# A decode sample's block choice on 32 partitions, put between the first head's maxima, with the clearing on GpSimd

**Trace summary.** How to read it: one execution, slowest core, us unless ns; L and a number is a source line. 1 busy time by engine, 2 the same in 40 slices (tenths; PEclk the granted TensorE clock), 3 DMA queues, 4 the chain that set the end, 5 groups by cost and what they waited for, 6 DMA issues and landing times.

```text
span 3672.0 us, 60016 instructions; the slowest of 8 cores (3656.0 to 3672.0 us)
## 1 busy us (share of the span) xinstructions
PE 3234.7 (88%) x22848; PEld 1962.7 (53%) x22848; DVE 1687.2 (46%) x3461; ACT 681.8 (19%) x1151; POOL 375.5 (10%) x538
## 2 busy tenths in 40 slices
PE   0999979788888889999999999994199999999994
PEld 0444434344455555666666666662156666666662
DVE  1666644766666552333333333347943333333334
ACT  0222221033334344310010000111131010010111
POOL 0000000032222221000000000000000100001000
PEclk9999989899999999999999999996599999999997
DMA  9788866233333326443544435442034544545445
GB/s 185 175 194 184 182 151 156 46 71 78 67 67 67 73 50 159 70 71 64 82 69 73 77 65 83 73 64 39 14 61 67 83 77 64 86 69 81 78 65 104
DMA packets 138192, 328.95 MB, mean 90 GB/s; under 512 B 49072, under 2 KB 66228, under 8 KB 128440
## 3 DMA queue, kind: packets, MB, share of 16 engines
q0 software_dynamic: 64224, 226.52, 37.6%
q1 hardware_dynamic: 73688, 98.60, 9.1%
HBM read 505.10 MB, written 33.88 MB: 147 GB/s over the span
## 4 chain that ended last, share of the span: by engine, by line
PE 82%; DVE 8%; issue 3%; DMA 3%; SPq 2%; ACT 1%; another core or an unknown queue 0%; DVEq 0%; ACTq 0%; POOL 0%; POOLq 0%
PE ps L682 54%; PE ps L386 5%; PE ps L372 5%; PE ps L563 4%; PE ps L547 2%; PE ps L614 2%; SPq L1569 2%; PE ps L580 2%; PE ps L581 2%; PE ps L425 2%; DVE big L1149 1%; DVE big L1444 1%; DMA v_own<-big 1%; DMA y_smp<-big 1%; PE ps L356 1%
## 5 line engine op out<-in xcount | busy, mean ns | idle before, releaser
L682 PE MATMUL ps<-big 128*128 128x354 bf16 (+2 forms) x13440 | 1999.3, 311 | 20.4 <-DVE big L1406 12.6
L682 PEld LDWEIGHTS ps<-big 128*128 128x128 bf16 x13440 | 1306.5, 97 | 713.0 <-issue 24.2
L1365 DVE TENSOR_TENSOR big<-ps,big 128x354 f32<-128x354 f32 (+2 forms) x432 | 225.4, 522 | 482.2 <-PE ps L682 481.9
L931 ACT ACTIVATE big<-big 128x354 f32<-128x354 f32 (+2 forms) x264 | 130.1, 494 | 1573.8 <-DVE big L1400 1157.2
L1149 DVE TENSOR_REDUCE big<-ps 128x2 f32<-128x512 f32 (+1 forms) x424 | 275.2, 668 | 169.9 <-PE ps L547 119.6
L1400 DVE TENSOR_TENSOR big<-ps,big 128x354 f32<-128x354 f32 (+2 forms) x264 | 137.6, 521 | 450.6 <-PE ps L682 425.9
L372 PE MATMUL ps<-big 128*128 128x512 bf16 x1024 | 239.7, 388 | 89.5 <-DVE big L956 89.5
L1403 DVE TENSOR_TENSOR big<-ps,big 128x354 f32<-128x354 f32 (+2 forms) x264 | 137.5, 521 | 350.9 <-PE ps L682 350.9
L871 ACT ACTIVATE big<-ps 128x512 bf16<-128x512 f32 (+5 forms) x400 | 223.4, 565 | 318.0 <-PE ps L581 230.8
L563 PE MATMUL ps<-big 128*128 128x512 bf16 (+1 forms) x1152 | 252.6, 318 | 28.5 <-DVE big L1177 16.4
L386 PE MATMUL ps<-big 128*128 128x512 bf16 x1024 | 234.4, 382 | 0.0
(11 more groups left out here) (238 smaller groups left out, 2095.6 us busy)
## 6 DMA issues: line engine op xcount, KB each, us to landing
big<-w_gate POOLq DMA_DIRECT2D x88, 512.0 KB, 5.4
big<-w_up POOLq DMA_DIRECT2D x88, 512.0 KB, 5.3
big<-w_down POOLq DMA_DIRECT2D x128, 352.0 KB, 4.7
big<-x_pc SPq DMA_DIRECT2D x32, 1024.0 KB
big<-w_cv POOLq DMA_DIRECT2D x24, 512.0 KB, 7.0
big<-x_res SPq DMA_DIRECT2D x16, 531.0 KB, 9.7
kt_scr<-big SPq DMA_DIRECT2D x64, 128.0 KB
v_scr<-big SPq DMA_DIRECT2D x64, 128.0 KB
```

The source lines that it names most:

```text
L682: ins = PE.matmul(PS[b][:, 0:n], wt[:, ch, :], rhs(ch)[:, c0:c0 + n], start=(ch == 0), stop=(ch == nch - 1))
L1365: ins = V.tensor_tensor(to, PS[banks[t]][:, 0:nn], to, ALU.add)
```

**Starting point.**

| what | value |
|---|---|
| median of the runs | 3665.1 us (lowest 3662.43) |
| the profiled execution's own time, its span | 3673.08 us, 3672.0 us |
| PE, DVE, ACT, POOL busy, share of the span | 88%, 46%, 19%, 10% |
| stretch 680 to 728 us: PE busy, DVE busy, granted clock | 27.70 us, 39.32 us, 0.72 |
| stretch 800 to 850 us: PE busy, DVE busy, granted clock | 44.55 us, 29.45 us, 1.00 |

**Task.**

```python
k_mean = jnp.mean(kb.astype(jnp.float32), axis=2)
gate = jnp.einsum('bqhd,bnhd->bhqn', qc.astype(jnp.float32), k_mean)
gate = jnp.where(blk[None, :] < own[:, None], gate, NEG_INF)
_, top = lax.top_k(gate, n_sel)
idx = jnp.concatenate([top.astype(jnp.int32), own_b.astype(jnp.int32)], axis=-1)
kg = kb[b_idx, idx, :, h_idx, :]
vg = vb[b_idx, idx, :, h_idx, :]
logits = jnp.einsum('bqhd,bhqsjd->bhqsj', qc, kg).astype(jnp.float32) * scale
```

**Change tried.** The sample's mean-key scores are laid out with one row for each pair of head and query. To get them from one accumulation, the queries stand in a tile `Qz` of 8 blocks of 32 columns each, zero but for four columns in each block. The tiles behind (scores, best eight, indices, one-hot, page numbers) have 32 partitions in place of 4, and an eighth of the elements on each. The last spread takes the identity matrix in place of `qsel`. Block picking, the sample's choice and the own scores stand after units 2, 4 and 10 on both engines, and `dec_rows2` after unit 34 in place of 30. GpSimd clears the tiles, and signals twice: after three of them, for which VectorE waits before it fills `Qz`, and after all, for which it waits after the units.

```diff
-    G4 = vA.take([4, 8, 64], F32); t8 = vA.take([4, 8, 8], F32); i8 = vA.take([4, 8, 8], U32); nf = vA.take([4, 24], F32)
-    OH = vA.take([4, 24, 64], F32); PR = vA.take([4, 24, 64], F32); phy = vA.take([4, 24, 2], F32); phm = vA.take([4, 8, 4, 6], F32)
+    G4 = vA.take([32, 64], F32); t8 = vA.take([32, 8], F32); i8 = vA.take([32, 8], U32); nf = vA.take([32, 3], F32)
+    OH = vA.take([32, 3, 64], F32); PR = vA.take([32, 3, 64], F32); phy = vA.take([32, 3, 2], F32); phm = vA.take([32, 32, 6], F32)
+    Qz = vA.take([128, 288], F32)
...
         def dec_rows():
             ps = fill_start("rows")
+            PE.wait_ge(*dq_v.at("Qz"))
             for h in range(8):
-                ins = PE.matmul(ps[0:NS, h * 64:(h + 1) * 64], QsT[:, h, :], kmS[:, h, :], start=True, stop=True)
+                ins = PE.matmul(ps[0:32, 0:64], Qz[:, h * 32:(h + 1) * 32], kmS[:, h, :], start=(h == 0), stop=(h == 7))
             ins.then_inc(*fl_mm.up("rows"))
...
-        gate_job(0)
-        dec_rows()
-        own_job()
         PE.wait_ge(*kt_ld[0].at(0))
         for u in range(NAU):
             max_unit(0, u)
             while cvn[0] < cv_upto(-1, u):
                 conv_matmul()
+            if u == 2:
+                gate_job(0)
+            if u == 4:
+                dec_rows()
+            if u == 10:
+                own_job()
             if u == 20:
                 own_max_job()
-            if u == 30:
+            if u == 34:
                 dec_rows2()
...
-        for kk in range(2):
-            V.wait_ge(*k_out[kk].at(62 + kk))
-            V.wait_ge(*v_out[kk].at(62 + kk))
-            V.wait_ge(*ko_out[kk].at(62 + kk))
-        V.wait_ge(*vo_out.at(63))
-        for j in range(2):
-            V.memset(BT[j][:, :], 0.0)
-        for j in range(2):
-            ins = V.memset(VV[j][:, :, 128:130], 1.0)
-        V.memset(SS[:, 24:28], NEG)
-        V.memset(YC[:, :, NOWN + NS:NOWN + NS + 2], 0.0)
-        V.memset(YC[:, :, NOWN + NS + NHH:NOWN + NS + NHH + 2], 0.0)
-        V.memset(mx[:, :, :], NEG).then_inc(*dq_v.up("init"))
-        V.wait_ge(*dq_v.at("init"))
+        V.wait_ge(*in_g.at("few"))
+        V.tensor_copy(Qz[:, :].rearrange("p (a b) -> p a b", a=8)[:, :, 0:NS], QsT[:, :, :]).then_inc(*dq_v.up("Qz"))
...
-            for h in range(8):
-                ins = V.max(t8[:, h, :], G4[:, h, :])
-            ins.then_inc(*ig_v.up("max"))
+            V.max(t8[:, :], G4[:, :]).then_inc(*ig_v.up("max"))
...
-            V.tensor_tensor(OH[:, :, :], iota[:, :].unsqueeze(1).broadcast_to([4, 24, 64]), nf[:, :].unsqueeze(2).broadcast_to([4, 24, 64]),
+            V.tensor_tensor(OH[:, :, :], iota[:, :].unsqueeze(1).broadcast_to([32, 3, 64]), nf[:, :].unsqueeze(2).broadcast_to([32, 3, 64]),
...
-            for q in range(4):
-                ins = V.tensor_scalar(phm[:, :, q, :], phy[:, :, :].rearrange("p (a b) c -> p a (b c)", a=8), qsel[:, q:q + 1], None, ALU.mult)
-            ins.then_inc(*ig_v.up("phm"))
+            V.tensor_tensor(phm[:, :, :], phy[:, :, :].rearrange("p a b -> p (a b)").unsqueeze(1).broadcast_to([32, 32, 6]),
+                            ident[0:32, 0:32].unsqueeze(2).broadcast_to([32, 32, 6]), ALU.mult).then_inc(*ig_v.up("phm"))
...
-        select(0)
-        dec_rows()
-        own_out()
         for u in range(NAU):
             max_take(u)
             conv_take(cv_upto(-1, u))
+            if u == 2:
+                select(0)
+            if u == 4:
+                dec_rows()
+            if u == 10:
+                own_out()
...
+        V.wait_ge(*in_g.at("all"))
         bias(0)
...
+        G.wait_ge(*q_v.at("tail"))
+        G.wait_ge(*kms_v.at(31))
...
+        G.memset(mx[:, :, :], NEG)
+        G.memset(SS[:, 24:28], NEG)
+        G.memset(Qz[:, :], 0.0).then_inc(*in_g.up("few"))
+        for j in range(2):
+            G.memset(BT[j][:, :], 0.0)
+        for j in range(2):
+            G.memset(VV[j][:, :, 128:130], 1.0)
+        G.memset(YC[:, :, NOWN + NS:NOWN + NS + 2], 0.0)
+        G.memset(YC[:, :, NOWN + NS + NHH:NOWN + NS + NHH + 2], 0.0).then_inc(*in_g.up("all"))
```

More of the change, by code:

```diff
@@ L108, in build_program @@
     pt_rows = din("pt_rows", [128, 32], I32)
-    pt_pair = din("pt_pair", [4, 128], I32)
+    pt_pair = din("pt_pair", [32, 128], I32)
     st_conv = din("st_conv", [128, 16]); st_pool = din("st_pool", [128, NCH * NPH])
@@ L121, in build_program @@
     c_addc = din("c_addc", [128, 144]); c_hv = din("c_hv", [128, NPH]); c_invc = din("c_invc", [128, 64])
-    c_smask = din("c_smask", [4, 4]); c_pio = din("c_pio", [128, 1]); c_iota = din("c_iota", [4, 64])
-    c_qsel = din("c_qsel", [4, 4]); c_pind = din("c_pind", [128, 16], BF16)
+    c_smask = din("c_smask", [4, 4]); c_pio = din("c_pio", [128, 1]); c_iota = din("c_iota", [32, 64])
+    c_pind = din("c_pind", [128, 16], BF16)
     c_ind8 = din("c_ind8", [128, 8]); c_cadd = din("c_cadd", [128, 24]); c_indq = din("c_indq", [128, 12])
@@ L137, in build_program @@
     gall = sb("gall", [128, 5, 16], F32); convw = sb("convw", [128, 8, 3], F32); psc = sb("psc", [128, 16], F32)
-    smask = sb("smask", [4, 4], F32); pio = sb("pio", [128, 1], F32); iota = sb("iota", [4, 64], F32); qsel = sb("qsel", [4, 4], F32)
+    smask = sb("smask", [4, 4], F32); pio = sb("pio", [128, 1], F32); iota = sb("iota", [32, 64], F32)
     pind = sb("pind", [128, 16], BF16); cst = sb("cst", [128, 2, NTL], F32); stc = sb("stc", [128, 8, 2], F32)
@@ L141, in build_program @@
     onesb = sb("onesb", [128, 128], BF16)
-    ptr = sb("ptr", [128, 32], I32); ptp = sb("ptp", [4, 128], I32); idxP = sb("idxP", [128, 32], I32); ptpf = sb("ptpf", [4, 2, 64], F32)
+    ptr = sb("ptr", [128, 32], I32); ptp = sb("ptp", [32, 128], I32); idxP = sb("idxP", [128, 32], I32); ptpf = sb("ptpf", [32, 2, 64], F32)
     epsb = sb("epsb", [128, 1], F32)
@@ L275, in build_program @@
     dq_v, dx_v, px_s = sig("dq_v"), sig("dx_v"), sig("px_s")
-    ig_v = sig("ig_v")
+    ig_v = sig("ig_v"); in_g = sig("in_g")
     kg_ld = [sig(f"kg_ld{i}", 16) for i in range(3)]; vg_ld = [sig(f"vg_ld{i}", 16) for i in range(3)]
@@ L480, in dec_rows2 @@
             ps = fill_start("rows2")
-            PE.matmul(ps[:, 0:192], onesf[0:NS, :], phm[:, :, :, :].rearrange("p a b c -> p (a b c)"), start=True, stop=True).then_inc(*fl_mm.up("rows2"))
+            PE.matmul(ps[:, 0:192], onesf[0:32, :], phm[:, :, :].rearrange("p a b -> p (a b)"), start=True, stop=True).then_inc(*fl_mm.up("rows2"))
         def bt_job(h, part):
@@ L1207, in dec_rows @@
             V.wait_ge(*fl_mm.at("rows"))
-            V.tensor_copy(G4[:, :, :].rearrange("p a b -> p (a b)"), PS[FB["rows",]][0:NS, :]).then_inc(*fl_v.up("rows"))
+            V.tensor_copy(G4[:, :], PS[FB["rows",]][0:32, 0:64]).then_inc(*fl_v.up("rows"))
             V.wait_ge(*fl_v.at("rows"))
-            for h in range(8):
-                ins = V.max(t8[:, h, :], G4[:, h, :])
-            ins.then_inc(*ig_v.up("max"))
+            V.max(t8[:, :], G4[:, :]).then_inc(*ig_v.up("max"))
             V.wait_ge(*ig_v.at("max"))
-            for h in range(8):
-                ins = V.max_index(i8[:, h, :], t8[:, h, :], G4[:, h, :])
-            ins.then_inc(*ig_v.up("idx"))
+            V.max_index(i8[:, :], t8[:, :], G4[:, :]).then_inc(*ig_v.up("idx"))
             V.wait_ge(*ig_v.at("idx"))
-            V.tensor_copy(nf[:, :].rearrange("p (a b) -> p a b", a=8), i8[:, :, 0:3]).then_inc(*ig_v.up("nf"))
+            V.tensor_copy(nf[:, :], i8[:, 0:3]).then_inc(*ig_v.up("nf"))
             V.wait_ge(*ig_v.at("nf"))
-            V.tensor_tensor(OH[:, :, :], iota[:, :].unsqueeze(1).broadcast_to([4, 24, 64]), nf[:, :].unsqueeze(2).broadcast_to([4, 24, 64]),
+            V.tensor_tensor(OH[:, :, :], iota[:, :].unsqueeze(1).broadcast_to([32, 3, 64]), nf[:, :].unsqueeze(2).broadcast_to([32, 3, 64]),
                             ALU.is_equal).then_inc(*ig_v.up("hot"))
@@ L1225, in dec_rows @@
                     V.wait_ge(*ig_v.at("phy", 0))
-                V.tensor_tensor(PR[:, :, :], OH[:, :, :], ptpf[:, pg, :].unsqueeze(1).broadcast_to([4, 24, 64]), ALU.mult).then_inc(*ig_v.up("pr", pg))
+                V.tensor_tensor(PR[:, :, :], OH[:, :, :], ptpf[:, pg, :].unsqueeze(1).broadcast_to([32, 3, 64]), ALU.mult).then_inc(*ig_v.up("pr", pg))
                 V.wait_ge(*ig_v.at("pr", pg))
@@ L1499, in gpsimd_program @@
             load(WQ[i % NWQ], w_cv[i - 8], NCH, wq_ld[i % NWQ].up(i))
+        G.wait_ge(*q_v.at("tail"))
+        G.wait_ge(*kms_v.at(31))
+        for kk in range(2):
+            G.wait_ge(*k_out[kk].at(62 + kk))
+            G.wait_ge(*v_out[kk].at(62 + kk))
+            G.wait_ge(*ko_out[kk].at(62 + kk))
+        G.wait_ge(*vo_out.at(63))
+        G.memset(mx[:, :, :], NEG)
[7 more added lines that the diff above has]
+        G.memset(YC[:, :, NOWN + NS + NHH:NOWN + NS + NHH + 2], 0.0).then_inc(*in_g.up("all"))
         def conv_weight(i):
@@ L1566, in sync_program @@
```

(7 more changed lines are left out.)

**After the run.** Run time stayed within half a per cent, down by 0.36%.

The median went from 3665.1 us to 3649.89 us, 15.2 us less. The ratio is 0.9964, with a 95% interval from 0.9952 to 0.9976; that is 13.2 us less (3665.1 x 0.0036), between 8.8 and 17.6.

The account below looks back on a forecast made before the run. The prediction took VectorE to bound the kernel where the change acts. Its terms, 19.3 - 2.5 - 6.5 + 1, gave about 11 us saved and a forecast of 3654 us, with a range from 3647 to 3662.

Parts of the forecast that it names:

- VectorE bounds the stage while it does the narrow choice: From the query tail's end to the first maximum, VectorE was taken as the bound; TensorE waits 11.63 us there.
- the choice: The sample's choice on VectorE: elements a partition fall from 1536 to 192, so 3.5 to 4 us replace 13.8.
- block picking: Picking blocks for head 0 on VectorE: about 2.2 us, which stays but stands between maxima.
- the own-key scores: Own scores on VectorE: 0.6 us, which stay but stand between maxima.
- the start of the maxima: After the query tail, VectorE waits 1.5 to 2.5 us for three GpSimd clears, does a small copy, starts about 686.
- the one on the place: In the first units, TensorE's lower clock gives VectorE room to hide perhaps 2 us of work between maxima.
- waits for a ScalarE copy: Between the maxima, waiting once or twice for a ScalarE copy before a bank is free takes 1 us back.
- The move of the clearing to GpSimd: Ahead of the first maximum, 2.8 us of clearing leave VectorE, which still waits 1.5 to 2.5 us for three clears.
- the prediction's sum: For the stretch from query tail into the maxima: 19.3 - 2.5 - 6.5 + 1 = about 11 us saved.
- the move of the page numbers' spread: Gather indices come four units later in the order, but their weights have over 10 us of room: no loss.
- nothing is given back behind the stage: Everything behind the changed stretch shifts as it is, so the whole saving of about 11 us reaches the end.
- The strongest way to slower: Short stops for the choice keep TensorE's clock low through most of head 0's maxima: some 20 us more, ending at 3672.

**Why the time fell by 13 us, and the prediction of 11.**

The measured outcome is 3649.9 us after 3665.1, a ratio of 0.9964 (0.9952 to 0.9976). The prediction was 3654 us, 11 us less, by the count that 19.3 us between the query tail and the first maximum become at most 2.5, that 6.5 us are put in between the maxima, and that 1 us of those is hidden.

- The main cause of the shorter time is the sample's choice on 32 partitions in place of four. It lasts as long as the elements on one partition need: a pass of 1536 elements took 1.75 us, one of 192 took 0.35, and the whole choice went from 13.94 to 3.88 us. With the layout alone in the kernel before, the stage from the query tail to head 0's bias transposes took 61.0 us in place of 71.1: 10.1 of the 12.9 us that the stage gained from before (71.1) to the changed kernel (58.2). With the four partitions put back into the changed kernel, it took 69.4 in place of 58.2. The Trainium skill (VectorE: DVE Perf Modes, section Why `tensor_reduce` can't reduce along partition axis) says that every partition is a lane of its own and that data stream along the free dimension; the trace agrees with its 1.75 and 0.35 us.
- That VectorE bounds the stage while it does the narrow choice was right. TensorE stopped for 11.63 us ahead of its third unit of maxima, and with the narrow choice between the units for 12.37 us.
- The prediction priced the choice at 3.5 to 4 us in place of 13.8 (measured 3.88 and 13.94), block picking at 2.2 (684.32 to 686.54) and the own-key scores at 0.6 (697.64 to 698.20). These terms held. It gave the start of the maxima, the wait for GpSimd's first clears with the copy behind it, up to 2.5 us; that took 1.3.
- One step that failed is the one on the place: that some 2 us of the choice are hidden in the slow first units when it stands between the maxima, and that waits for a ScalarE copy take back 1. With the choice put back ahead of the units and all else as in the changed kernel, the stage took 56.3 us, less than its 58.2. VectorE's work is the same in both orders and TensorE stops about 2 us in each; the waits for ScalarE came, two of 0.84 us on every core, and with the choice ahead there are none. Some of the changed kernel's cores lose the full clock behind the stop for the choice, which is what the traces show. The difference of 1.9 us is not far from the noise: a mean of eight cores that spread from 55.5 to 61.5 us can move by about 1 us from one run to another (an estimate, their standard deviation of 2.5 us over the root of 8).
- The move of the clearing to GpSimd, counted at 2.8 us less what VectorE waits for it, brought the first maximum from 3.6 to 1.8 us after the start of the tail's last add. In the changed kernel next to nothing of it reached the end: with the clearing back on VectorE the stage took 58.3 us in place of 58.2, since TensorE at its lower clock comes to its third unit late enough. Where the choice stands ahead of the units, the same move took the stage from 59.1 to 56.3 us. So the prediction's sum, which adds clearing and place as terms of their own, is wrong in form: together they gave 0.9 us (59.1 to 58.2), and the clearing alone 2.8.
- The prediction gave the move of the page numbers' spread from unit 30 to unit 34 no effect. It was worth 1.9 us in the kernel with the layout alone (61.0 at 30, 59.1 at 34), where 1.8 us of it lie behind unit 24. In the changed kernel the difference is 1.9 us too (60.1 at 30, 58.2 at 34), but only 1.3 of it lie behind unit 24, where the move can act. At 30 TensorE waited 1.09 us for a PSUM bank that VectorE was still reading, in a piece that was thin already, and ran at the lower clock behind it; most of the gain is that clock. That nothing is given back behind the stage held: from there to the output projection the cores' mean was 662.5 us before and 659.7 after.
- So 12.9 us are 10.1 for the layout, 1.9 for the spread's unit and 0.9 for place and clearing together. The first is far above what separates two runs; the last isn't.
- That the total came within about 2 us of the measured one is in part luck. By the measured terms the count is 19.3 - 1.3 - 6.7 = 11.3 us, with 6.7 for what stands between the maxima. The prediction's wait was 1.2 us too long and it counted 1 us as hidden that was not, which nearly cancel; and it lacked the 1.9 us of the spread.
- The strongest way to slower, a TensorE at its lower clock through most of the first head's maxima, came true in part on three of eight cores: a granted clock of 0.83 in the stage against 0.93, and 61 us in place of 56. It cost 5 us there and not 20, as the clock came back within some units each time. (20 us on the predicted 3654 would be 3674, not the 3672 that the prediction names.)

**What to carry to other kernels.**

A small computation on few partitions can bound a whole stage: look for groups whose form has few partitions and many elements, and spread the rows over partitions, even if that takes a zero-padded operand and a wait of its own. Weaving such a piece between the steps of a two-buffer pipeline hides no more than the other engine can run ahead; shorten it first, and try the simple place as well: here it would have been 1.9 us better. Two moves that act on the same wait are to be measured together and apart, as one can be worth 2.8 us or 0.1 by where the other stands. Before a small matmul is slipped into a stream, see whether the PSUM bank that it gets was just filled: four units later the same matmul did not wait, though a unit behind it still did.

**What the runs showed of the hardware.**

- The same program had stages of 55.5 to 61.5 us on the eight cores of one execution, with the same VectorE work (44.1 and 43.9 us on the two compared), by the number of times the granted clock fell to its lower level of 1.2 GHz. Over the stage, 0.83 went with 60.8 to 61.5 us, and 0.92 to 0.93 with 55.5 to 56.4. The Trainium skill (TensorE: Matmul & The Clock Gate, on its second failure mode) tells of short idle times between groups of matmuls, from cycling through PSUM banks, that make the clock swing between two levels. The trace agrees in part: on core 3 of the changed kernel the first two drops come behind stops of 0.84 and 2.11 us and of 0.84 and 0.61 us, but core 6 had stops of 0.84 and 2.30 us where core 3 had the first, and kept the full clock.
- The copy of 32 elements a partition that fills the padded queries took 0.86 us whenever GpSimd was clearing, and 0.18 us whenever it was not, in three kernels of either kind. In the trace it starts at 680.43 beside GpSimd's clear of 1064 elements (680.27 to 681.26) and ends at 681.29, with it. The Trainium skill (SBUF — State Buffer, section SBUF: two separate sides) says that VectorE, in an operation that uses two ports, and GpSimd need the same port pair, and that the one that starts first has it for its whole instruction while the other is blocked. The trace agrees: the clear starts first, and the copy ends with it. It cost 0.68 us of the time that clearing elsewhere was to win.
